# The down phase of a squared-ReLU MLP in six chunks of five feature pairs instead of five of six, with another scratch layout and another order of window fills

**Profile.** The page is one execution under the profiler, slowest core; times in us unless marked ns, Lnnn a source line. Parts: engine busy times, 40 slices in busy tenths (PEclk is TensorE's granted clock), DMA queues, the critical chain, the costliest instruction groups (busy, mean ns, idle before and its releaser), DMA issues.

```text
span 2931.1 us, 58886 instructions
## 1 busy us (share of the span) xinstructions
PE 2724.1 (93%) x25059; PEld 2573.4 (88%) x25059; DVE 1949.4 (67%) x2358; ACT 1091.9 (37%) x1593; POOL 351.9 (12%) x362
## 2 busy tenths in 40 slices
PE   8999999999998988999999999999898888888897
PEld 8988888888887666999899999999888888888896
DVE  3364545455453687788877888878667766666676
ACT  3222122122212355445545555555433332333332
POOL 2011001011010221111012122121200000000002
PEclk9999999999999899999999999999999999999998
DMA  7889999999999722776176656666766454555632
GB/s 238 302 314 403 413 394 411 409 402 408 406 374 355 231 84 85 203 206 193 60 225 188 194 177 197 189 187 197 258 217 202 138 168 140 160 174 155 201 95 90
DMA packets 541576, 691.84 MB, mean 236 GB/s; under 512 B 25083, under 2 KB 466524, under 8 KB 530898
## 3 DMA queue, kind: packets, MB, share of 16 engines
q1 hardware_dynamic: 454322, 419.09, 44.7%
q10 hardware_dynamic: 73120, 127.70, 12.2%
q0 software_dynamic: 13872, 141.28, 12.0%
HBM read 589.21 MB, written 98.79 MB: 235 GB/s over the span
## 4 chain that ended last, share of the span: by engine, by line
DVE 16%; DMA 12%; PE 11%; ACT 6%; issue 5%; POOL 2%; SPq 0%; ACTq 0%; DVEq 0%; POOLq 0%
DMA raw<-in_w_down 9%; DVE raw L2655 6%; DVE wl L2643 5%; PE big_G L2309 3%; DMA raw<-in_w_up 3%; PE big_G L2311 3%; PE big_G L2310 3%; ACT wh L2447 2%; DVE big_wl L2643 2%; ACT base L2518 1%; DVE base L2787 1%; POOL base L2906 1%; ACT big_wh L2447 1%; POOL ff_made L2906 1%; ACT base L2506 0%
## 5 line engine op out<-in xcount | busy, mean ns | idle before, releaser
L471 PE MATMUL prj_G<-prj_xh,prj_wh 128*128 128x280 f32 (+1 forms) x1696 | 502.5, 296 | 8.9 <-ACT prj_stage L611 7.1
L2447 ACT ACTIVATE wh<-raw 128x768 fp32r<-128x768 f32 (+1 forms) x333 | 311.3, 938 | 532.6 <-DVE raw L2655 249.4
L473 PE MATMUL prj_G<-prj_xh,prj_wl 128*128 128x280 f32 (+1 forms) x1696 | 496.8, 293 | 0.0
L472 PE MATMUL prj_G<-prj_xl,prj_wh 128*128 128x280 f32 (+1 forms) x1696 | 495.9, 292 | 0.0
L2643 DVE TENSOR_TENSOR wl<-raw,wh 128x768 fp32r<-128x768 f32 (+1 forms) x333 | 374.2, 1131 | 117.6 <-ACT wh L2447 117.4
L726 DVE STREAM_TRANSPOSE prj_kT<-base 128x4096 f32<-128x4096 f32 x64 | 284.4, 4445 | 250.1 <-PE prj_S L504 250.0
L2655 DVE TENSOR_TENSOR raw<-raw 128x768 f32<-128x768 f32 (+1 forms) x280 | 293.5, 1069 | 168.1 <-DMA raw<-in_w_down 160.3
L2309 PE MATMUL big_G<-ff_window,wh 128*128 128x272 f32 x1116 | 330.7, 296 | 64.4 <-DVE wl L2643 64.2
L471 PEld LDWEIGHTS prj_G<-prj_xh,prj_wh 128*128 128x128 f32 x1696 | 323.1, 191 | 33.4 <-issue 32.3
L2311 PE MATMUL big_G<-ff_window,wl 128*128 128x272 f32 x1116 | 327.6, 294 | 0.0
L2310 PE MATMUL big_G<-ff_window,wh 128*128 128x272 f32 x1116 | 327.3, 293 | 0.0
(11 more groups left out here) (489 smaller groups left out, 6452.8 us busy)
## 6 DMA issues: line engine op xcount, KB each, us to landing
prj_v_nat<-in_cache_v SPq DMA_DIRECT2D x242, 512.0 KB
raw<-in_w_up SPq DMA_DIRECT2D x128, 512.0 KB, 4.9
raw<-in_w_down SPq DMA_DIRECT2D x160, 384.0 KB, 5.8
u_scratch<-base SPq DMA_DIRECT2D x60, 952.0 KB, 6.6
ff_window<-u_scratch ACTq DMA_DIRECT2D x70, 816.0 KB, 6.3
prj_raw<-in_w_in ACTq DMA_DIRECT2D x103, 512.0 KB
raw<-in_w_out SPq DMA_DIRECT2D x60, 512.0 KB, 5.0
prj_scratch<-prj_stage ACTq DMA_DIRECT2D x53, 280.0 KB
```

The source lines that it names most:

```text
L471: mm(out, w_hi[:, k, m], xh[:, k0 + k, cols], start=(first and k == 0), stop=False)
L472: mm(out, w_hi[:, k, m], xl[:, k0 + k, cols], start=False, stop=False)
L473: last = mm(out, w_lo[:, k, m], xh[:, k0 + k, cols], start=False, stop=(end and k == nk - 1))
L2447: A(ring(ring_h, n, wide), src, ACT.Copy).then_inc(hi_done, 1)
```

**Starting point.**

- median of 3 runs: 2931.86 us
- the profiled execution, its own time: 2932.83 us
- its span in the trace: 2931.1 us
- mean granted TensorE clock: 0.971
- PE busy: 2724.1 us (93%)
- VectorE busy: 1949.4 us (67%)
- ScalarE busy: 1091.9 us (37%)
- window fills (`ff_window<-u_scratch`): 70 DMAs of 816 KB
- weight loads of the down phase (`raw<-in_w_down`, 384 KB): 160 DMAs

**Reference program.**

```python
D_MODEL = 2048
D_FF = 4 * D_MODEL

x = layer_norm(ALPHA * x + h @ w_out, ln1_g, ln1_b)
u = jax.nn.relu(x @ w_up)
return layer_norm(ALPHA * x + (u * u) @ w_down, ln2_g, ln2_b)
```

**Patch.**

`CH` goes from 6 to 5: six chunks of eight visits, each visit with products of 5 x 3 matmuls, so the number of matmuls stays and the visits go from 40 to 48. The window has 24 slots of 5440 bytes per partition instead of 20 of 6528, so ten slots are filled ahead, two in each of the visits 2 to 6 of a chunk, and four in its last visit (before: two in each of the visits 3 to 5, eight in the last). `u_scratch` keeps the blocks of a chunk outside the partitions, so a fill reads pieces of 1088 bytes where it read 6528 in a row, and a spill writes one stretch for each combination. Places in the `raw` buffer, the order of the first fills and the order of the last plain block's loads are moved to suit.

```diff
-CH = 6
+CH = 5
-    LAST_FREE = (3, 2, 0, 1)
+    LAST_FREE = (3, 0, 2, 1)
-    FIVE = [all_raw[:, CH * P * j:CH * P * (j + 1)].rearrange("p (k n) -> p k n", k=CH) for j in range(5)]
+    FIVE = [all_raw[:, at:at + CH * P].rearrange("p (k n) -> p k n", k=CH) for at in (0, KH * P, (KH + CH) * P, (KH + 2 * CH) * P, 3 * KH * P)]
-        NSLOTS = 20
+        NSLOTS = 24
-        AT_SLOT = (0, 3, 8, 11, 1, 2, 6, 7, 12, 13, 14, 15, 18, 19, 16, 17, 4, 5, 9, 10)
-        FREED_BY = {0: (0,), 1: (1, 2), 3: (3, 10, 11), 4: (4, 5, 6, 7), 5: (8, 9, 12, 13)}
-        spare_at, after_at = region + 14 * SLOT, region + 6 * SLOT
+        AT_SLOT = (0, 7, 10, 16, 13, 1, 2, 3, 8, 9, 14, 15, 17, 18, 19, 20, 21, 22, 23, 4, 5, 6, 11, 12)
+        FREED_BY = {0: (0, 1), 1: (2,), 2: (3,), 3: (4, 12, 13), 4: (5, 6, 7, 8, 9), 5: (10, 11)}
+        spare_at, after_at = region + 17 * SLOT, region + 6 * SLOT
...
-                    sp.dma_start(dram["u_scratch"][chunk, j, :, :, k, :].rearrange("c p t -> p c t"),
+                    sp.dma_start(dram["u_scratch"][chunk, j, :, k, :, :].rearrange("c p t -> p c t"),
...
-                ac.dma_start(window[:, AT_SLOT[at % NSLOTS], :, :].bitcast(F32), dram["u_scratch"][chunk, j, PLACE[n]])\
+                ac.dma_start(window[:, AT_SLOT[at % NSLOTS], :, :].bitcast(F32), dram["u_scratch"][chunk, j, PLACE[n]].rearrange("k p t -> p k t"))\
...
-                        ac.wait_ge(spilled[i], 32 * CH // 2)
-                if product == 5:
-                    ac.wait_ge(combo_lo, NUP)
+                        ac.wait_ge(spilled[i], 32 * -(-CH // 2))
...
+                if ending:
+                    first_window(2)
...
-                if more and p == 3:
+                if more and p == 2:
                     for i in range(2):
-                        ac.wait_ge(spilled[i], 32 * (CH // 2) * (chunk + 2))
-                    ac.wait_ge(up_done, product_at(g - NPAIR + 4, 6) if chunk > 0 else product_at(NUP - 1, 6))
+                        ac.wait_ge(spilled[i], 32 * ((CH * (chunk + 2) + 1 - i) // 2))
+                    if chunk == 0:
+                        ac.wait_ge(combo_lo, NUP)
+                    ac.wait_ge(up_done, product_at(g - 3, 6))
                 for n in (3, 4):
                     high_of(g, n)
                     if more and p == NPAIR - 1:
                         for j in range(2):
-                            fill_window(chunk + 1, n, j)
-                if more and 3 <= p < 6:
+                            fill_window(chunk + 1, n + 2, j)
+                if more and 2 <= p < 7:
                     for j in range(2):
-                        fill_window(chunk + 1, p - 3, j)
+                        fill_window(chunk + 1, p - 2, j)
...
                 for n in (5, 6):
                     high_of(g, n)
-                    if more and p == NPAIR - 1:
-                        for j in range(2):
-                            fill_window(chunk + 1, n, j)
...
-    dram["u_scratch"] = nc.dram_tensor("u_scratch", (NCHK, 2, 7, P, CH, HALF_M), F32, kind="Internal").ap()
+    dram["u_scratch"] = nc.dram_tensor("u_scratch", (NCHK, 2, 7, CH, P, HALF_M), F32, kind="Internal").ap()
```

**Forecast.** The down phase was taken as bound by a loop of weight load and VectorE, less by TensorE. Visits +34 us, disturbances -8, first window -5, clock -4 gave +17 us: 2949 us, range 2910 to 2978.

**Outcome.** Run time went up by 0.88%.

The changed kernel takes 2958.35 us (median of 5 runs, 2947.74 to 2968.25) against 2931.86 us: 1.0088 of the time before, 95% interval 1.0066 to 1.0111, which is 26 us slower (19 to 33 us). Its profiled execution took 2960.1 us, its span is 2958.4 us. Its five runs lie over 20.5 us, the five that the kernel before has in this comparison over 6.7 us.

The account below looks back on a forecast made before the run.

Parts of the forecast that it names:

- the other terms: Against +34 us for the visits: -8 us for fill disturbances, -5 us for the first window, -4 us for the clock.
- What sets a visit: Down phase: a loop of weight load and VectorE, less TensorE; undisturbed visit 16.08 us, 5.59 load and 10.49 work behind it.
- The forecast for the visits: Down phase without fills: 48 visits of 14.1 us, 677 us, against 40 of 16.08 us, 643 us: +34 us.
- The first window: First window 1.9 MB smaller, which gives some 5 us.
- The later fills: Down phase: disturbances from filling visits and chunk ends fall from 86 to 78 us; smaller bursts give 4 us of clock.
- A filling visit of the kernel before: Before the change, twelve filling visits cost 2.9 us each and four chunk changes 12.7 us each, 86 us.
- A filling visit of the changed kernel: After: filling load about 7.3 us (+2.4), five per chunk; chunk-end load about 8.5 us (+3.6); five chunks give 78 us.
- The clock: Smaller bursts give a few us more, 4 in the sum, at the clock that falls to 0.68 behind them.
- the other side: Fills in 1088-byte pieces let weights through: filling visits cost 1 us, chunk ends 2 us, disturbances 35 us, kernel about 2906 us.

**Why the prediction was right in the sum, and which terms were mis-sized.**

The forecast was 2949 us, 17 us slower; measured were 26 us slower (19 to 33 us). The slowdown was right in its direction and its cause. What the other terms were to give back, 17 us in all, was put too high: the runs show about 8 us, and don't show them clear of noise.

**What sets a visit: right.** The prediction said that the down phase is bound by a loop in which each visit waits for a weight load and then for VectorE's sums, residues and additions, and less by TensorE. With all later window fills left out, a visit of six feature pairs took 16.19 us and one of five took 14.24 us, at a granted clock of 1.00. Cutting only the bytes of the awaited load from 320 KB to 64 KB took 43 us off the kernel with chunks of five without those fills, and the visit then stood at TensorE's own floor of 13.19 us. One bound was closer than the prediction had it: at that pace the larger visit needs 15.83 us of TensorE, so the kernel before was only 0.4 us a visit above TensorE's floor.

**The main cause: the visit's fixed share, paid 48 times instead of 40.** The change is slower because of its eight more visits. A visit shrank by 1.95 us of 16.19 us, 12%, where its work shrank by a sixth; at that slope about 16.19 - 6 x 1.95 = 4.5 us of it is fixed (an estimate), and eight more of that are 36 us. In the chain the load went from 5.6 us to 4.9 us, and 1.4 us of additions to `y` in the loop did not shrink at all. The ops on VectorE carry a fixed part too: 640 columns 0.822 us, 768 columns 0.955 us, 1024 columns 1.221 us, so about 1.04 ns a column and 0.16 us in each of them. The Trainium skill, "VectorE: DVE Perf Modes", section on the TRN2 errata, says that VectorE's instructions on SBUF pay a fixed cost each, and gives (N + 151) / 0.96 ns for an fp32 tensor_tensor add; worked out for 640 columns that is an estimate of 824 ns, and the trace agrees with 822 ns. Without fills the smaller visit is 1.05 us above its TensorE floor of 13.19 us, where the larger one is 0.4 us above its own. 48 visits of 14.24 us are 36 us more than 40 of 16.19 us, and the two kernels without later fills differ by 33 us (ratios 0.9790 and 0.9676, uncertain by about 15 us) to 37 us (medians). The forecast for the visits was +34 us, or +29 us with the 5 us that the smaller first window was to give back, which these two kernels still have in them.

**The first window: 5 us forecast, 1 to 2 us found.** The last matmul of the up phase ends at 2110.4 us before and at 2110.7 us after; the load for the third visit of the down phase goes out at 2157.52 and 2152.24 us. That is 5.5 us sooner, of which two visits of 14.03 instead of 16.08 us are 4.1 us. What held it up is on the chain: in pieces of 1088 bytes ScalarE's issues of the first fills took 3.35, 3.13, 2.42 and 2.21 us, where no issue of a fill took more than 1.07 us before. In the changed kernel with the old layout none took more than 1.4 us.

**The later fills: 12 us forecast, the gain smaller and not clear of noise.** The prediction let them give back 8 us, because 25 lighter filling visits and five lighter chunk ends disturb less than 12 and four heavy ones, and 4 us of clock. By the ratios the fills after the first chunk cost 1 - 0.9676 = 3.2% (95 us) before and 1.0088 - 0.9790 = 3.0% (87 us) after, 8 us less, but each with an uncertainty of 11 to 12 us, so that the times alone don't show that anything was given back. In the traces the stretch from the first to the last visit's first sum is 90 us longer with fills before and 85 us longer after, 6 us less. Three steps of it were off:

- A filling visit of the kernel before was priced at 2.9 us over a clean one and a chunk's end at 12.7 us. For the filling visit this was already more than the longer load alone gives (8.33 us against 5.59 us, 2.7 us); the means in the trace are 3.2 and 13.2 us.
- A filling visit of the changed kernel was priced at 2.4 us over a clean one and a chunk's end at 3.6 us; the means in the trace are 2.8 and 4.2 us. The load behaved as forecast (7.2 us in the mean of 25, forecast 7.3 us), and 0.4 us a visit lies behind it. In 13 of the 25 visits the chain leaves the loop behind the load and runs over TensorE, in part at 0.23 us a matmul, the pace at the lower of the clock's two levels (1.2 GHz), where it is 0.12 us before and after; there the steps behind the load take 9.8 us in the mean, in the other 12 visits 9.4 us, in a clean one 9.2 us. So the clock behind the wait is a part of it. With these prices the disturbances come to 91 us in both kernels, and nothing is left of the 8 us. The chain in one such visit:

```profile
2194.14 0.39 PE big_G L2309
...
2195.32 0.23 PE big_G L2310
...
2198.81 0.12 PE big_G L2311
```

- The clock was to give 4 us, and it gave nothing that the trace shows: the mean granted clock over the stretch of the fills is 0.94 before (2140 to 2850 us) and 0.94 after (2140 to 2880 us). The shorter waits at the chunk ends stand against the waits of 13 more filling visits.

**The layout: a gain that the forecast held only for the other side.** The prediction named, as the way to a faster kernel, that pieces of 1088 bytes let the weight loads through. They do, where there is a long burst: with the layout alone, chunks of six and eight fills at the chunk's end, the awaited load went from 18.3 us to 15.7 us and the kernel to 2924.72 us, 0.9951. With chunks of five the burst is four fills, the awaited load at the chunk ends is 7.9 to 9.5 us with the new layout and 7.3 to 8.8 us with the old one, and the times with and without it can't be told apart (1.0088 and 1.0113, intervals overlap). So the balance by ratios is: +33 us for eight more visits, and -8 us for what the fills cost, in which the layout and the smaller burst are set against 13 more filling visits. Compared with the layout alone, the chunks of five cost 1.0088 - 0.9951 = 1.4%, 40 us.

The Trainium skill, "DMA: Bandwidth & Descriptors", section "Queues, rings and completion order", says that a DMA engine takes turns between queues by whole packets. With such turns larger pieces would give the fills' queue more bytes in a turn. That this is the mechanism is argued and not shown, but the shares agree with it: in the burst the weights' queue moved 1.18 MB of 6.09 MB in 16 us with pieces of 6528 bytes, and 1.45 MB of 5.54 MB with pieces of 1088.

What stays open: with the additions to `y` cut to a quarter the kernel without later fills became 22 us faster, uncertain by about 13 us, where 40 us were expected. The issues in the sync queue, which came into the chain with 0.37 and 0.53 us, are one reason, and the split was not measured. So that the additions are in the loop is shown, and their exact share of the visit is not. Also not taken apart from the number of visits are the new places in the `raw` buffer and the order of the loads.

**What to carry to other kernels.**

When the same work is cut into more rounds, price the round by its longest loop of waits, not by its busy engines, and split each link into what shrinks with the round and what doesn't: here 12% off the round for a sixth less work cost 36 us, although the matmuls in all rounds together were the same. A burst of transfers that is spread over several rounds is won only if each of those rounds has slack for its part. In this loop, without slack, every filling round paid 2.4 us for its longer load and 0.4 us more behind it. Small pieces in a bulk transfer can be worth their extra DMA time, where a transfer that is waited for shares the engines with it in a long burst; look also at what their issues cost the queue that makes them.

**What the runs showed of the hardware that was not expected.**

- Fills in pieces of 1088 bytes took more DMA time for each byte than fills in pieces of 6528 bytes, in the kernel with chunks of six: over 2140 to 2760 us, 23.4% of 16 engines for 47.84 MB against 20.1% for 46.90 MB, 14% more for a byte. The kernel was 14 us faster with them all the same.
- The issue of a fill on ScalarE's queue took 0.54 us in the median in the changed kernel, where it was 0.45 us before and again with the old layout put back. In the first window it took up to 3.35 us in the changed kernel and up to 5.19 us with the new layout alone, where it took at most 0.90 us before.
- In the changed kernel, after waits of TensorE of 2.6 to 3.7 us in the filling visits of the first chunk, the granted clock of the next 8 us was 0.79 or 0.83; behind the wait at the first chunk's end it was 0.83 too. In the kernel before, behind a wait of 12 us at a chunk's end, it was 0.50. After five waits of 1.9 to 2.4 us in the two kernels it was 1.00. Two stretches of 8 us around a wait of a filling visit (columns: us; PE, PEld, DVE, ACT and POOL busy with instructions; PEclk; DMA share; GB/s):

```profile
2168.00:2176.00 8.00, 5.37 (x43) 5.15 (x42) 2.49 (x5) 2.05 (x3) 0.00 (x0) 1.00 0.99 295
2176.00:2184.00 8.00, 7.20 (x45) 7.20 (x46) 7.00 (x13) 2.21 (x3) 0.00 (x0) 0.79 0.25 66
```
